# Small loads, the sums of squares of the second FFN's norm, and its gate and product moved between engines and memories

### Which function is being tuned?

```python
# first block, opening
h = jnp.concatenate([meta, x], axis=1)
a = rmsnorm(h, norm_mix_g[i])
proj = a @ w_in[i]
...
# second block, end
x = x + mixed @ w_out[l]
h2 = rmsnorm_2(x, norm2_g[l])
u = causal_dwconv(h2 @ w_ff_up[l], conv_ff_w[l], conv_ff_b[l])
gate, val = jnp.split(u, 2, axis=-1)
x = x + (jax.nn.silu(gate) * val) @ w_ff_down[l]
```

### What was edited?

In the opening, the meta tokens and the gain are loaded through ScalarE's queue instead of between the two halves of the input on SyncE's. GpSimd starts its first weight split only when the sums of squares are added up (sq_total). The normed meta tokens are kept in PSUM instead of SBUF. The first key panels wait for four evicted rows instead of eight, and the last four chunks of the second query panel come after those of the keys and the first query panel. At the second FFN's norm the squares are written by ScalarE into two PSUM banks and summed by VectorE, one chunk behind the split; GpSimd's sums between the splits are gone. In the FFN's loop the tanh of the gate, the gated value and the product are kept in the PSUM banks of the scaled panels instead of SBUF, and ScalarE runs one Tanh on a constant ahead of the loop.

```diff
--- before.py
+++ after.py
@@ -294,6 +294,7 @@
         DF_T = [PS[:, 2, :], PS[:, 3, :]]
         OC_TURN = [PS[:, 5, :], PS[:, 6, :]]
         WO2_BANKS = [PS[:, b, :] for b in (3, 6, 4, 7)]
+        SQUARES = [PS[:, 5, :], PS[:, 2, :]]
         SCALED = [PX[:, 0, :], PX[:, 1, :], PB6, PB7]
         PX_flat = PX[:, :, :].rearrange("p a n -> p (a n)")
 
@@ -378,6 +379,7 @@
             return PJ[:, p % 2, p % 4 // 2 if name in FOUR_DEEP else 0, :]
 
         EARLY, RSTD_META, RSTD_MIX = PS[:, 3, :], PS[:, 1, 0:META], PS[:, 3, :]
+        META_NORMED = PS[:, 1, META:META + P].rearrange("p (k m) -> p k m", m=META)
         EYE = PS[:, 3, P + KC:2 * P + KC]
         ROWS_T = [PS[:, b, :] for b in (0, 2, 4, 5, 6, 7, 0, 2)]
         NORMED = [PB6, PB7]
@@ -414,8 +416,6 @@
                 sp.dma_start(XR[:, :, half_d], x[0].rearrange("(t p) d -> p t d", p=P)[:, :, half_d]).then_inc(x_loaded[h], 16)
 
             input_half(0)
-            sp.dma_start(XM[:], meta_tokens).then_inc(meta_loaded, 16)
-            sp.dma_start(VR[V_MIX:V_MIX + KC, 0, :], norm_mix_g.rearrange("o (c p) -> (o c) p", p=P)).then_inc(gain_loaded, 16)
             input_half(1)
 
             w1, w2 = w_in[0], w_in_2[0]
@@ -561,6 +561,7 @@
                 for p in range(first + turns * SLOTS, last):
                     split(p % SLOTS, 16 * (p // SLOTS + 1 + twice), p, kc)
 
+            pool.wait_ge(sq_total, 1)
             splits(0, FIRST["dn2"])
             splits(FIRST["dn2"], FIRST["xa"], GROUPS[2][1])
             splits(FIRST["xa"], FIRST["wo2a"])
@@ -568,13 +569,6 @@
                 p = FIRST["wo2a"] + j
                 split(p % SLOTS, 16 * (p // SLOTS + 1 + j // SLOTS + 1), p, M2_KC)
             splits(FIRST["wo2b"], FIRST["gv0"] + 2, twice=2)
-
-            pool.sem_inc(ss_added["n2"], 1)
-            pool.memset(SS[:], 0.0).then_inc(ss_added["n2"], 1)
-            for c in range(KC):
-                pool.wait_ge(sq_ready["n2"], c + 1)
-                pool.wait_ge(ss_added["n2"], c + 2)
-                nc.gpsimd.tensor_tensor(SS[:], SS[:], T1[:, c % 4], ALU.add).then_inc(ss_added["n2"], 1)
             splits(FIRST["gv0"] + 2, FIRST["ed2"], twice=2)
             splits(FIRST["ed2"], PANELS, GROUPS[2][1], twice=2)
 
@@ -723,10 +717,11 @@
             def first_queries(c, k):
                 panel("qi", c, c, a_x, mix, ks=[k], owner="here")
 
-            pe.wait_ge(h0_ready, KC)
+            pe.wait_ge(h0_ready, 4)
             pe.wait_ge(meta_lo, 1)
             first_keys(0)
             first_keys(1)
+            pe.wait_ge(h0_ready, KC)
             first_queries(0, 0)
             first_queries(0, 1)
             for k in (2, 3):
@@ -737,6 +732,7 @@
             for k in range(4, KC):
                 first_keys(k)
                 first_queries(0, k)
+            for k in range(4, KC):
                 first_queries(1, k)
             for p in (2, 3):
                 panel("qi", p, p, a_x, mix)
@@ -1068,6 +1064,8 @@
             for e, credit in ((freed["act"], CREDIT), (v_ready, 1), (pt_ready, 1), (y_ready, 1)):
                 act.sem_inc(e, credit)
 
+            act.dma_start(XM[:], meta_tokens).then_inc(meta_loaded, 16)
+            act.dma_start(VR[V_MIX:V_MIX + KC, 0, :], norm_mix_g.rearrange("o (c p) -> (o c) p", p=P)).then_inc(gain_loaded, 16)
             act.wait_ge(const_step, 8)
             go(small[:, 127:128], eps_t[:], ACT.Sqrt)
             act.wait_ge(gain_turned, 1)
@@ -1099,7 +1097,7 @@
             for k in range(3, 6):
                 residual_rows(k)
             act.wait_ge(meta_normed, 1)
-            go(XH[:, :, 0:META], TM[:], ACT.Copy).then_inc(meta_hi, 1)
+            go(XH[:, :, 0:META], META_NORMED, ACT.Copy).then_inc(meta_hi, 1)
             high(0)
             residual_rows(6)
             high(1)
@@ -1416,9 +1414,11 @@
                 else:
                     act.wait_ge(freed["dve"], LETGO["wo2b"]["dve"] + o - 5)
                 go(BH[:, o], H[:, o], ACT.Identity, bias=zero_t[:], scale=VEC[:, 0, V_N2 + o:V_N2 + o + 1]).then_inc(b_hi, 1)
-                act.wait_ge(ss_added["n2"], max(o - 1, 1))
-                go(T1[:, o % 4], H[:, o], ACT.Square).then_inc(sq_ready["n2"], 1)
+                if o >= 2:
+                    act.wait_ge(ss_added["n2"], o + 1)
+                go(SQUARES[o % 2], H[:, o], ACT.Square).then_inc(sq_ready["n2"], 1)
             root("n2")
+            go(small[:, 46:47], eps_t[:], ACT.Tanh)
             for g, (c0, n) in enumerate(GROUPS):
                 name = f"gv{g}"
                 with act.Fori(0, n // 2) as i:
@@ -1433,10 +1433,10 @@
                                scale=VEC[:, 2, bass.ds(q + (FFC * m + c0), 1)]).then_inc(conv_base, 1)
                             if m == 0:
                                 act.wait_ge(taps_done, i * 4 + (2 * c0 + 2 * j + 1))
-                                go(SG[:, j], T1[:, 2 * j], ACT.Tanh, scale=0.5).then_inc(tanh_ready, 1)
+                                go(SCALED[2 * j], T1[:, 2 * j], ACT.Tanh, scale=0.5).then_inc(tanh_ready, 1)
                         act.wait_ge(ff_step, q + (FFC + c0 + 1))
                         act.sem_inc(act_seen, 1)
-                        go(pick(AH, q), T2[:, j], ACT.Copy).then_inc(a_hi, 1)
+                        go(pick(AH, q), SCALED[2 * j + 1], ACT.Copy).then_inc(a_hi, 1)
             feed("fin2", "ed2", None, None, None)
             act.wait_ge(ss_summed["fin2"], 1)
             go(small[:, 112:116], PB6[:, 0:QB], ACT.Sqrt, bias=eps_t[:], scale=1.0 / D).then_inc(rt_ready["fin2"], 1)
@@ -1491,7 +1491,7 @@
                 ts(DG[:, t * P:(t + 1) * P], EYE, small[:, 84 + t:85 + t], None, ALU.mult).then_inc(dg_dve, 1)
             dve.wait_ge(mix_turned, 1)
             dve.wait_ge(meta_gained, 1)
-            tt(TM[:], TM[:], RSTD_META.unsqueeze(1).to_broadcast([P, KC, META]), ALU.mult).then_inc(meta_normed, 1)
+            tt(META_NORMED, TM[:], RSTD_META.unsqueeze(1).to_broadcast([P, KC, META]), ALU.mult).then_inc(meta_normed, 1)
             for k in range(KC + 1):
                 if k < KC:
                     dve.wait_ge(h0_ready, max(k + 1, min(5 + k, 6)))
@@ -1501,7 +1501,7 @@
                         op0=ALU.mult, op1=ALU.mult).then_inc(mix_normed, 1)
                 if k == 0:
                     dve.wait_ge(meta_hi, 1)
-                    tt(XL[:, :, 0:META], TM[:], XH[:, :, 0:META].bitcast(F32), ALU.subtract).then_inc(meta_lo, 1)
+                    tt(XL[:, :, 0:META], META_NORMED, XH[:, :, 0:META].bitcast(F32), ALU.subtract).then_inc(meta_lo, 1)
                 else:
                     dve.wait_ge(a_hi, A_USE["mix"] + k)
                     tt(XL[:, k - 1, META:N], NORMED[(k - 1) % 2], XH[:, k - 1, META:N].bitcast(F32), ALU.subtract).then_inc(a_lo, 1)
@@ -1971,6 +1971,15 @@
                     dve.wait_ge(wo2_out, 3 * (o // 4) + o % 4 + 1)
                 tt(H[:, o], WO2_BANKS[o % 4], H[:, o], ALU.add).then_inc(wo2_free if o < 6 else freed["dve"], 1)
 
+            def sum_square(o):
+                dve.wait_ge(sq_ready["n2"], o + 1)
+                if o == 0:
+                    nc.vector.tensor_copy(SS[:], SQUARES[0]).then_inc(ss_added["n2"], 1)
+                else:
+                    dve.wait_ge(ss_added["n2"], o + 2)
+                    tt(SS[:], SQUARES[o % 2], SS[:], ALU.add).then_inc(ss_added["n2"], 1)
+
+            dve.sem_inc(ss_added["n2"], 2)
             last_residual(0)
             for o in range(KC):
                 if o + 1 < KC:
@@ -1978,6 +1987,9 @@
                 dve.wait_ge(b_hi, B_USE["n2"] + o + 1)
                 stt(out=BL[:, o], in0=H[:, o], scalar=VEC[:, 0, V_N2 + o:V_N2 + o + 1], in1=BH[:, o].bitcast(F32),
                     op0=ALU.mult, op1=ALU.subtract).then_inc(b_lo, 1)
+                if o >= 1:
+                    sum_square(o - 1)
+            sum_square(KC - 1)
             late_scale("n2")
             for g, (c0, n) in enumerate(GROUPS):
                 name = f"gv{g}"
@@ -2000,7 +2012,7 @@
 
                         def low_part(j):
                             dve.wait_ge(a_hi, i * 2 + (j + A_USE[f"ff{g}"] + 1))
-                            tt(pick(AL, i * 2 + j), T2[:, j], pick(AH, i * 2 + j).bitcast(F32), ALU.subtract).then_inc(a_lo, 1)
+                            tt(pick(AL, i * 2 + j), SCALED[2 * j + 1], pick(AH, i * 2 + j).bitcast(F32), ALU.subtract).then_inc(a_lo, 1)
 
                         dve.wait_ge(a_lo, q + (A_USE[f"ff{g}"] - 1))
                         scale_product(0)
@@ -2009,11 +2021,11 @@
                         earlier_taps(0)
                         scale_product(1)
                         dve.wait_ge(tanh_ready, q + (FFC + c0 + 1))
-                        stt(out=SG[:, j], in0=SG[:, j], scalar=1.0, in1=t1[:, 0], op0=ALU.add, op1=ALU.mult).then_inc(silu_ready, 1)
+                        stt(out=us[0], in0=us[0], scalar=1.0, in1=t1[:, 0], op0=ALU.add, op1=ALU.mult).then_inc(silu_ready, 1)
                         earlier_taps(1)
```

(2 more changed lines are left out.)

### What does the profiler show before the change?

One profiled execution on the slowest core, in us unless ns is written; L12 is line 12 of the kernel. 1 busy time (PEld: TensorE's weight loads), 2 busy tenths in 40 slices (PEclk: granted clock), 3 DMA queues, 4 the chain that ended last, 5 costly groups with the idle time before them and its releaser, 6 DMA issues.

```text
span 1592.0 us, 23214 instructions
## 1 busy us (share of the span) xinstructions
PE 1562.8 (98%) x7901; PEld 1300.8 (82%) x7901; DVE 814.1 (51%) x1157; ACT 385.0 (24%) x767; POOL 923.8 (58%) x545
## 2 busy tenths in 40 slices
PE   6999999999999999999999999999999999999998
PEld 5769999988888888888888888777777878888886
DVE  5257850233326265642343246779626771783574
ACT  3221120033333013110010013456544230220122
POOL 4645555534445667666666667653547656666652
PEclk8999999999999999999999999999999999999998
DMA  4322323322222433333333333221212323333322
GB/s 165 110 67 82 91 81 93 92 65 55 68 69 80 149 90 106 93 100 99 93 97 101 93 91 108 80 79 54 67 52 80 93 79 106 93 104 94 93 79 93
DMA packets 266133, 142.61 MB, mean 90 GB/s; under 512 B 6381, under 2 KB 263685, under 8 KB 265813
## 3 DMA queue, kind: packets, MB, share of 16 engines
q1 hardware_dynamic: 264757, 139.23, 30.0%
q10 hardware_dynamic: 1312, 2.49, 0.4%
HBM read 137.38 MB, written 4.19 MB: 89 GB/s over the span
## 4 chain that ended last, share of the span: by engine, by line
PE 87%; DVE 5%; issue 3%; ACT 3%; POOL 1%; DMA 1%; DVEq 0%; ACTq 0%; SPq 0%; POOLq 0%
PE PS L617 66%; PE PS L615 12%; PE PS L807 1%; PE PS L826 1%; PE PS L916 1%; ACT T L1431 1%; PE PS L760 1%; DVE T L1995 1%; DVE PS L1991 1%; POOL SS L577 1%; PE PS L817 1%; DVE T L1998 0%; PE PS L827 0%; PE PS L883 0%; PE PS L1061 0%
## 5 line engine op out<-in xcount | busy, mean ns | idle before, releaser
L550 POOL TENSOR_SCALAR WH<-RAW 128x1024 fp32r<-128x1024 f32 (+1 forms) x259 | 283.5, 1095 | 620.8 <-DMA RAW<-in_w_in_dram 280.0
L552 POOL TENSOR_TENSOR WL<-RAW,WH 128x1024 fp32r<-128x1024 f32 (+1 forms) x259 | 625.5, 2415 | 21.6
L617 PE MATMUL PS<-BH,WH 128*128 128x512 f32 x928 | 366.9, 395 | 2.4 <-POOL WL L552 1.9
L617 PE MATMUL PS<-BL,WH 128*128 128x512 f32 x928 | 362.0, 390 | 0.0
L617 PE MATMUL PS<-BH,WL 128*128 128x512 f32 x928 | 361.7, 390 | 0.0
L617 PEld LDWEIGHTS PS<-BH,WH 128*128 128x128 f32 x928 | 174.5, 188 | 43.9 <-issue 5.4
L617 PE MATMUL PS<-AH,WH 128*128 128x512 f32 x528 | 206.7, 391 | 2.2 <-ACT AH L1439 1.4
L617 PE MATMUL PS<-AL,WH 128*128 128x512 f32 x528 | 205.7, 390 | 0.5 <-DVE AL L2003 0.3
L617 PE MATMUL PS<-AH,WL 128*128 128x512 f32 x528 | 205.5, 389 | 0.0
L617 PEld LDWEIGHTS PS<-BH,WL 128*128 128x128 f32 x928 | 174.7, 188 | 36.9 <-issue 1.4
L617 PEld LDWEIGHTS PS<-BL,WH 128*128 128x128 f32 x928 | 174.6, 188 | 36.9
(11 more groups left out here) (315 smaller groups left out, 1921.9 us busy)
## 6 DMA issues: line engine op xcount, KB each, us to landing
RAW<-in_w_in_dram SPq DMA_DIRECT2D x89, 512.0 KB, 3.5
RAW<-in_w_ff_up_dram SPq DMA_DIRECT2D x44, 512.0 KB, 3.7
RAW<-in_w_gate_dram SPq DMA_DIRECT2D x22, 512.0 KB, 3.7
RAW<-in_w_up_dram SPq DMA_DIRECT2D x22, 512.0 KB, 3.7
RAW<-in_w_down_dram SPq DMA_DIRECT2D x16, 512.0 KB, 4.2
RAW<-in_w_ff_down_dram SPq DMA_DIRECT2D x16, 512.0 KB, 4.2
RAW<-in_w_out_dram SPq DMA_DIRECT2D x10, 512.0 KB, 4.1
RAW<-in_w_conv_out_dram SPq DMA_DIRECT2D x8, 512.0 KB, 4.2
```

The costliest lines, as they stand in the source:

```text
L550: nc.gpsimd.tensor_scalar(WH[:, slot, 0:kc], RAW[:, slot, 0:kc], 1.0, 1.0, ALU.mult, ALU.mult).then_inc(w_hi, 1)
L552: nc.gpsimd.tensor_tensor(WL[:, slot, 0:kc], RAW[:, slot, 0:kc], WH[:, slot, 0:kc].bitcast(F32), ALU.subtract).then_inc(w_ready, 1)
L617: last = mm(bank_of(name, i)[0:rows], w[:, w_at, k, 0:rows], a[:, k, :], start=st, stop=sp_)
```

### What were the times without the change?

| what | us |
|---|---|
| time, median of three runs | 1594.62 |
| the profiled execution, its own time | 1593.76 |
| its span in the trace | 1592.0 |
| TensorE matmul busy | 1562.8 (98%) |
| VectorE busy | 814.1 (51%) |
| ScalarE busy | 385.0 (24%) |
| GpSimd busy | 923.8 (58%) |
| TensorE busy in 0 to 6.6 us, in 6.6 to 23.53, in 23.53 to 40 | 0.00, 10.45, 16.47 |
| TensorE busy in 1195 to 1225, in 1280 to 1330, in 1500 to 1560 | 27.83, 47.71, 59.68 |
| VectorE in the second FFN, mean of one: bank by factor in PSUM (L1991), tap from PSUM (L1998) | 0.691, 0.748 |

### Did it help?

Run time went down by 0.84%.

The kernel after took 1581.55 us (median of four runs, 1580.05 to 1582.91) against 1594.31 us for the kernel before, run beside it: a ratio of 0.9916, 95% interval 0.9899 to 0.9933. The profiled execution took 1581.19 us, its span is 1579.4 us.

A forecast was written before the change was run, and what follows sets the result against it. The prediction took TensorE to bound the kernel, busy 1562.8 of 1592.0 us, with only its idle stretches to shorten. It summed 4.5 + 1.9 + 2.0 - 0.4 = 8.0 us and forecast 1586.6 us, between 1582.5 and 1590.8.

The forecast's parts named there:

- the granted clock: TensorE's clock level; the prediction does not mention it and gives it no term in the sum.
- the price of VectorE's pace at the second norm: Second norm: VectorE's added sums give back some of the gain; 0.4 us subtracted in the sum.
- The opening: Up to the first panels: earlier small loads, shorter add and meta tokens' low part; 4.5 us gained.
- a share for VectorE's pace: Opening: VectorE's 1.45 us per chunk eats part of the gain, leaving 4.5 us.
- The second norm: Second FFN's norm: TensorE's 1.9 us wait for low weights goes, less 0.4 us in the sum.
- The price of a sum: Second norm: VectorE gains eight sums of about 0.7 us each.
- the half to one microsecond: Second norm: what VectorE's eight added sums may give back of the gain.
- The FFN: FFN loop: TensorE profits only where it waited at the start of a down-projection; 2 us, the rest hidden.
- VectorE's saving: FFN loop: low part with a PSUM operand saves VectorE about 2 us per pair.
- The way to the other side: First FFN panels paced by VectorE, norm's factor delayed, opening still load-bound: 1598 us; slower had chance 0.04.

The follow-up runs named there:

- the first pair of traces: Profiles of the kernel before and the whole change from the first comparison: spans 1592.0 and 1579.4 us.
- the larger comparison: The whole change run once more against the kernel before: 1579.78 us to 1590.56 us, ratio 0.9936 (0.9921 to 0.9951).

### Why the forecast had the right sign and too small a size

The main cause of the faster time: VectorE's operations on two SBUF tiles no longer wait for GpSimd's weight splits at the places where TensorE waits for VectorE. In the opening two such operations became 3.2 us shorter, and with the small loads ahead the first panels start 5.8 us earlier (23.53 to 17.71 us); in the FFN TensorE's waits at the down-projections went, 3.7 us. With the opening alone the kernel took 1586.44 us, with the product in PSUM alone 1588.87, against 1591.8 before; both together with one split of GpSimd held clear of the attention took 1580.52 us, in the range of the whole change's 1579.78. Where GpSimd was let start its splits early again, the add of five sums took 2.27 us instead of 0.17.

The forecast of 8.0 us failed in four terms of its sum: the opening and the FFN were sized 3.2 us too small together, the granted clock was put at nothing, and the price of VectorE's pace at the second norm, put at 0.4 us, was 2.5. The last miss went the other way and kept the total closer than its parts were, which is luck.

Point by point:

- **The opening was forecast at 4.5 us: right mechanism, under-sized term.** The 5.8 us to the first key panel are: 1.0 from the earlier small loads, 1.6 from the add, 0.2 from the steps to the factors' product, 1.0 because that product ran at full clock (1.12 in place of 2.08 us), 1.6 from the meta tokens' low part, 0.4 because the first keys no longer wait for the last evicted row. The forecast had the loads, the add and the low part, but neither the clock nor the eviction wait, and took off a share for VectorE's pace that came to 0.4 us. Up to the first index product it was 6.0 us in the first pair of traces; over all profiles the old opening took 56.5 to 58.8 us and the new one with the hold 50.8 to 52.4, according to where the clock was low.
- **The second norm was forecast at 1.9 us less 0.4 us: this step failed.** The wait for weights went and gave 2.1 us, but VectorE's pace gave back 2.5 us in the whole change (22.8 to 25.3 us) and 1.5 us with the sums moved alone, which made no difference to the time (1592.49 against 1591.8 us). The price of a sum, 0.7 us, was right (0.68). The 0.4 us lay below the half to one microsecond that the forecast itself had named, and both lie below what was measured. What was left out is that the low parts of the rows still read two SBUF tiles: GpSimd's splits, one of which now runs where its sums stood, stretched four of the eight to 1.57 to 2.82 us in place of 0.75. All eight took 11.3 us, 10.4 before, when GpSimd's sums stretched them too; the moved sums, 5.6 us, came on top, and TensorE's late starts at 1201.34, 1211.44 and 1213.30 us add to 2.4 us.
- **The FFN was forecast at 2.0 us: right mechanism, under-sized term.** It gave 3.7 us. The three listed waits before add to 2.5 us, but the starts of TensorE's matmuls show more: at the four places where a split product came late, one of which the list leaves out (1313.97 us), they come 3.7 us later in all than at one every 0.23 us. A listed wait leaves out part of its cost: at the second norm after the change, matmuls started at 1209.97, 1211.44 and 1211.78 us in place of every 0.23 us, so a listed wait of 1.07 us cost 1.35. VectorE's saving was counted as 2 us per pair, the low parts alone; with the two other operations it is 4.7 us. That it is hidden apart from these waits was right.
- **The granted clock was not in the sum, and this failed too.** The execution profiled before had a fall of the clock behind its 1.85 us wait, worth 1.6 us, besides the 1.0 us of the factors' product. At the end, where the clock falls as well, the two traces of the whole change took 11.4 and 11.5 us and the eight others 12.3 to 12.5; why is open. All timed runs show the clock's part: five runs of the kernel before had a mean granted clock of 0.998 or more and took 1587.2 to 1589.3 us, while seven of the whole change with such a clock took 1579.0 to 1581.4, about 7 us less. Most runs of the kernel before had 0.991 to 0.997 and took up to 1597.1. So of the 10.2 us (7.8 to 12.6) of the larger comparison some 3 us, an estimate from these runs, go with a clock that fell less often.
- **The way to the other side** was VectorE pacing the first FFN panels at over 2 us a chunk. It did so (low parts started at 1203.06, 1207.00 and 1209.70 us), but it had three low parts done when TensorE began these panels at 1203.24 us, and TensorE waited 1.3 us in all.

A measurement that at first spoke against this: the whole change without the moved sums took 1584.39 us, 4.6 us more than the whole change. The norm had no part in it. In that kernel a split of GpSimd began 0.03 us before a small operation of VectorE in the differential attention, held it for 2.47 us instead of 0.35, and TensorE stood 2.27 us and then ran at half clock: 4.4 us of the attention, gone in the trace when that split alone was made to wait (1580.52 us). With the same rearranged code and no wait the median was only 1.5 us higher (1579.13 to 1586.41 us), so the meeting need not come in every execution. In the traced executions the moved sums went with a gain there, but not by anything they compute. In both profiles of the whole change GpSimd began the split ahead of that one 3.9 to 4.0 us after its weights were issued, and that split met an earlier operation at a price of 0.9 us; in the five traced kernels with the new opening and the old sums it began 5.2 to 5.5 us after, and the last few packets of that load moved about 1 us behind nearly all the rest. Why they came late is open; the slower kernel and the whole change differ only in the instructions of the second norm, over 100 us later.

### What carries over to other kernels?

Where GpSimd works through SBUF all the time, look for VectorE operations with two SBUF inputs on the path to the busiest engine: put one operand in PSUM, or make GpSimd wait where it would start just ahead of them. Do not take a sum of listed waits for what they cost: here 2.5 us of them cost 3.7, and one of 1.85 us was followed by a fall of the clock worth 1.6 more. And when a part seems to be worth something only in company, cut the span at fixed instructions first: the difference may sit in a stage that nobody touched.

### What did the runs show of the hardware?

The time that VectorE lost to GpSimd did not depend on the size of VectorE's operation in these rows: 128 by 5 numbers took 2.27 us in place of 0.17, 128 by 128 took 2.47 in place of 0.35, and 128 by 512 took 2.82 in place of 0.75, so 2.1 us each, behind a split of 2.34 to 2.40 us that had begun 0.03 to 0.12 us ahead of it. With one operand in PSUM the same engine took 0.68 to 0.76 us for 128 by 512 beside running splits. The Trainium skill ("SBUF — State Buffer", section SBUF: two separate sides) says that the pair of ports shared by the two engines is an exclusive lock, "not a bandwidth split", taken also by a VectorE operation with two SBUF inputs against a GpSimd operation that reads SBUF; these rows agree.

The clock is not a fixed price of a wait. After a wait of 2.2 to 2.3 us in the attention the granted clock fell to half in four of four profiles; after 1.8 to 1.9 us at the second norm in two of seven, and after 2.1 to 2.2 us ahead of the first key panels in two of six. A fall cost 1.6 us at the norm, and about 2.7 us in the attention (an estimate: 4.4 us less 1.7 us of longer waits, 3.5 against 1.8), about as much as the wait before it.
